# Softmax sums of an attention stage sent by DMA through a thin tile for their reciprocal

### Which function is being tuned?

```python
x = x + 0.5 * swiglu(rms_norm(x, ffn1_norm), ...)
h = rms_norm(x, mix_norm); u = h @ w_in        # fourier 512 | q 8x64 | k 2x64 | v 2x64
f_out = fourier_mixer(u[..., :512], fnet_w, fnet_b)
a_out = gqa_attention(q, k, v, q_norm, k_norm)
x = x + concat([f_out, a_out]) @ w_out
x = x + 0.5 * swiglu(rms_norm(x, ffn2_norm), ...)
y = rms_norm(x, final_norm)
```

```python
scores = einsum('bqhgd,bkhd->bhgqk', q_blk, k) * scale
p = softmax(scores, axis=-1)
out = einsum('bhgqk,bkhd->bqhgd', p, v)
```

### What does the change do?

The softmax sums stand in one row of each accumulator. Both accumulators are now copied out whole. The sync queue writes one row of sums of each head to DRAM (`den`), reads the 1024 numbers back as a tile of 128 partitions by 8, VectorE takes its reciprocal, and the sync queue writes that to DRAM and reads it back, repeated over 64 partitions, into the halves of the two copies that held sums. In the list of tags `rcp` and `om` stand further behind `acc`. The first product of the second FFN waits for the last `om`.

```diff
@@ Schedule.attention
                     self.put("acc", s, i)
-                    pending += [("rcp", s, i, 0), None, ("rcp", s, i, 1), None, ("om", s, i)]
+                    pending += [None, None, None, None, ("rcp", s, i), None, None, None, None, ("om", s, i), None]
@@ build_program
+    den_d = nc.dram_tensor("den", [2, 1024], F32, kind="Internal").ap()
...
+        thin = sb("thin", [128, 2, 8], F32)
@@ sync_program
+                elif kind == "acc":
+                    _, s, i = tag
+                    w.wait_ge(*after("acc", (s, i, 1)))
+                    if (s, i) != (0, 0):
+                        w.wait_ge(*after("thin", (s, i - 1) if i else (0, 15)))
+                    sp.dma_start(out=den_d[0:1, 0:512], in_=osb[i % 2][64:65, :]).then_inc(*tick("sums", (s, i, 0), 16))
+                    sp.dma_start(out=den_d[0:1, 512:1024], in_=dsb[i % 2][0:1, :]).then_inc(*tick("sums", (s, i, 1), 16))
+                    w.wait_ge(*after("sums", (s, i, 1)))
+                    if (s, i) != (0, 0):
+                        w.wait_ge(*after("rcp", (s, i - 1) if i else (0, 15)))
+                    sp.dma_start(out=thin[:, 0, :], in_=den_d[0, :].rearrange("(p f) -> p f", p=128)).then_inc(*tick("thin", (s, i), 16))
+                elif kind == "rcp":
+                    _, s, i = tag
+                    w.wait_ge(*after("rcp", (s, i)))
+                    if (s, i) != (0, 0):
+                        w.wait_ge(*after("wide", (s, i - 1) if i else (0, 15)))
+                    sp.dma_start(out=den_d[1, :].rearrange("(p f) -> p f", p=128), in_=thin[:, 1, :]).then_inc(*tick("inv", (s, i), 16))
+                    w.wait_ge(*after("inv", (s, i)))
+                    sp.dma_start(out=dsb[i % 2][0:64, :], in_=den_d[1:2, 0:512].partition_broadcast(64)) \
+                        .then_inc(*tick("wide", (s, i, 0), 16))
+                    sp.dma_start(out=osb[i % 2][64:128, :], in_=den_d[1:2, 512:1024].partition_broadcast(64)) \
+                        .then_inc(*tick("wide", (s, i), 16))
@@ pool_program, om
-                    w.wait_ge(*after("rcp", (s, i, 1)))
+                    w.wait_ge(*after("wide", (s, i)))
@@ vector_program, gu
+                    if tag[2:] == (2, 0, 0, 0):
+                        w.wait_ge(*after("om", (s, 15)))
@@ vector_program, acc and rcp
-                    dve.tensor_copy(out=o[0:64, :], in_=bank(4)[0:64, :]).then_inc(*tick("acx", (s, i, 0)))
-                    dve.tensor_copy(out=d[0:64, :], in_=bank(4)[64:128, :]).then_inc(*tick("acc", (s, i, 0)))
-                    dve.tensor_copy(out=o[64:128, :], in_=bank(5)[64:128, :]).then_inc(*tick("acx", (s, i, 1)))
-                    dve.tensor_copy(out=d[64:128, :], in_=bank(5)[0:64, :]).then_inc(*tick("acc", (s, i, 1)))
+                    dve.tensor_copy(out=o, in_=bank(4)).then_inc(*tick("acc", (s, i, 0)))
+                    dve.tensor_copy(out=d, in_=bank(5)).then_inc(*tick("acc", (s, i, 1)))
...
-                    _, s, i, half = tag
-                    d = dsb[i % 2][:, 256 * half:256 * half + 256]
-                    w.wait_ge(*after("acc", (s, i, 1)))
-                    dve.reciprocal(out=d, in_=d).then_inc(*tick("rcp", (s, i, half)))
+                    _, s, i = tag
+                    w.wait_ge(*after("thin", (s, i)))
+                    if (s, i) != (0, 0):
+                        w.wait_ge(*after("inv", (s, i - 1) if i else (0, 15)))
+                    dve.reciprocal(out=thin[:, 1, :], in_=thin[:, 0, :]).then_inc(*tick("rcp", (s, i)))
```

### What did one profiled run look like?

How to read it: one execution, slowest core, us unless ns; L and a number is a source line. 1 busy time by engine, 2 the same in 40 slices (tenths; PEclk the granted TensorE clock), 3 DMA queues, 4 the chain that set the end, 5 groups by cost and what they waited for, 6 DMA issues and landing times.

```text
span 2916.5 us, 38091 instructions; the slowest of 8 cores (2908.4 to 2916.5 us)
## 1 busy us (share of the span) xinstructions
PE 2719.3 (93%) x13048; PEld 1153.7 (40%) x13048; DVE 1399.9 (48%) x1922; ACT 955.7 (33%) x1247; POOL 239.9 (8%) x273
## 2 busy tenths in 40 slices
PE   1899999889899999999989999998889998999997
PEld 1344444443322434444434444444233233444443
DVE  1443434655445754343574434357354467343436
ACT  2211111467777311111241111126778760111113
POOL 1000001130000000000010000023100011000000
PEclk9799999999999999999989999999999999999999
DMA  9202224230211060224471211261120105022202
GB/s 206 55 1 44 44 44 44 80 68 1 59 47 41 1 123 3 42 44 60 94 191 33 44 20 25 44 112 62 17 58 30 58 1 80 8 44 44 44 1 116
DMA packets 115417, 155.45 MB, mean 53 GB/s; under 512 B 41888, under 2 KB 85280, under 8 KB 114720
## 3 DMA queue, kind: packets, MB, share of 16 engines
q0 software_dynamic: 95504, 77.21, 19.2%
q1 hardware_dynamic: 19728, 75.80, 7.3%
HBM read 200.84 MB, written 29.36 MB: 79 GB/s over the span
## 4 chain that ended last, share of the span: by engine, by line
PE 89%; DVE 5%; issue 3%; DMA 2%; ACT 1%; POOL 0%; DVEq 0%; ACTq 0%; POOLq 0%
PE pp L940 21%; PE pp L921 20%; PE pp L925 20%; PE pp L804 9%; PE pp L791 5%; PE pp L882 3%; PE pp L953 2%; PE pp L817 2%; DMA arena<-ffn_w_down 2%; PE pp L779 1%; DVE hbuf L1175 1%; PE pp L848 1%; PE pp L916 1%; PE pp L859 1%; ACT junk L998 0%
## 5 line engine op out<-in xcount | busy, mean ns | idle before, releaser
L1021 ACT ACTIVATE arena<-pp 128x512 f32<-128x512 f32 x352 | 210.4, 598 | 1560.9 <-PE pp L921 1516.2
L1199 DVE TENSOR_TENSOR arena<-pp,arena 128x512 bf16<-128x512 f32 x336 | 232.5, 692 | 932.5 <-PE pp L925 930.1
L940 PE MATMUL pp<-arena 128*128 128x512 bf16 (+1 forms) x2816 | 657.0, 382 | 22.9 <-DVE xs L1214 21.5
L921 PE MATMUL pp<-hm,arena 128*128 128x512 bf16 x2688 | 646.0, 384 | 29.7 <-DMA arena<-ffn_w_down 25.0
L925 PE MATMUL pp<-hm,arena 128*128 128x512 bf16 x2688 | 636.8, 380 | 0.0
L1057 ACT ACTIVATE arena<-pp 128x1024 bf16<-128x1024 f32 x512 | 520.4, 1025 | 164.6 <-PE pp L791 99.4
L1214 DVE SCALAR_TENSOR_TENSOR xs<-pp,xs 128x512 f32<-128x512 f32 x768 | 517.4, 690 | 104.3 <-DVE xs L1214 73.5
L940 PEld LDWEIGHTS pp<-arena 128*128 128x128 bf16 (+1 forms) x2816 | 274.1, 98 | 391.7 <-issue 90.7
L921 PEld LDWEIGHTS pp<-hm,arena 128*128 128x128 bf16 x2688 | 263.6, 99 | 352.4 <-issue 46.3
L925 PEld LDWEIGHTS pp<-hm,arena 128*128 128x128 bf16 x2688 | 263.7, 98 | 319.9 <-issue 4.9
L804 PE MATMUL pp<-arena 128*128 128x512 bf16 x1024 | 306.6, 391 | 1.1 <-DVE arena L1259 0.9
(11 more groups left out here) (96 smaller groups left out, 1305.8 us busy)
## 6 DMA issues: line engine op xcount, KB each, us to landing
arena<-ffn_w_gate POOLq DMA_DIRECT2D x20, 1024.0 KB, 13.0
arena<-ffn_w_up POOLq DMA_DIRECT2D x20, 1024.0 KB, 17.7
arena<-ffn_w_down POOLq DMA_DIRECT2D x20, 1024.0 KB, 21.9
xs<-x SPq DMA_DIRECT2D x32, 512.0 KB, 11.9
y<-xs SPq DMA_DIRECT2D x32, 512.0 KB, 4.7
park<-xs SPq DMA_DIRECT2D x24, 512.0 KB, 4.5
xs<-park SPq DMA_DIRECT2D x24, 512.0 KB, 7.0
xs<-csmat SPq DMA_DIRECT2D x4, 2048.0 KB, 11.5
```

Of the source, the lines that this page charges most:

```text
L921: ins = pe.matmul(bank(q), lhsT=wg[:, d, ci * 128:(ci + 1) * 128], rhs=rhs(d), start=(d == 0), stop=(d == 7))
L940: ins = pe.matmul(bank(b), lhsT=ab[lo:128, ci, cols], rhs=wd[lo:128, ci, dh * 512:(dh + 1) * 512], start=(ci == 0), stop=(ci == n_c - 1))
L1021: act.activation(out=out, in_=bank(k % 2 * 2, 64 if half else 128), func=AF.Silu).then_inc(*tick("silu", tag[1:]))
L1199: dve.tensor_tensor(out=actb[o % 2][:, ci, :], in0=bank(k % 2 * 2 + 1), in1=silub[k % 2], op=ALU.mult) \
```

### What were the times without the change?

| what | value |
|---|---|
| time, median of 3 runs | 2916.32 us (2915.26 to 3254.85) |
| the profiled execution, its own time | 2918.1 us |
| its span on the slowest core | 2916.5 us (8 cores: 2908.4 to 2916.5) |
| TensorE matmuls (PE) busy | 2719.3 us, 93% of the span |
| VectorE (DVE) busy | 1399.9 us, 48% |
| ScalarE (ACT) busy | 955.7 us, 33% |
| GpSimd (POOL) busy | 239.9 us, 8% |
| chain that ended last | PE 89%, DVE 5%, issue 3%, DMA 2% |

### What did the forecast say?

The prediction took TensorE to be the limit in attention. From 2916 us it took 13 us of recovered waits and added 10 us for the DMA hops, about 2913 us, range 2896 to 2945.

### What happened to the run time?

Change in run time: -0.55%.

The changed kernel takes 2903.23 us (median of 7 runs, 2897.67 to 3377.7) beside 2919.77 us for the kernel before in the same comparison: a ratio of 0.9945, 95% interval 0.9933 to 0.9957. It is faster by 0.55%, some 16 us. The longest runs are executions in which the cores of a die ran at a lower clock; the ratio leaves them out.

A forecast was written before the change was run, and what follows sets the result against it.

The forecast's parts named there:

- TensorE bounds attention, and VectorE's time counts only where TensorE waits: First sequence's attention, 341 us: TensorE busy 320.9 us, VectorE 167.6; VectorE time is worth something only where TensorE waits for it.
- A full copy costs what a half copy does: Accumulator copies in attention: four half copies of about 0.69 us become two full ones of the same length, saving 1.4 us a round.
- A third of TensorE's waits comes back, 13 us: Attention: most TensorE waits are for evictions queued behind VectorE's copies and reciprocals; a third of 40 us returns, about 13 us.
- the ceiling: Attention: TensorE waits at most 20 us a sequence, 341.0 less 320.9, so at most 40 us can be gained.
- Two hops (DMA steps) of 2 to 3 us each overrun the distance to the reciprocal by 0 to 2 us, and the banks absorb it: Attention rounds: the schedule hides about 5.3 us of two hops; two banks of slack absorb most of the 0 to 2 us overrun.
- Rounds that meet the large loads wait about 5 us, twice a sequence, and are charged 10 us in all: Attention rounds colliding with the 2 MB load or twelve 512 KB loads wait longer, perhaps 5 us twice a sequence.
- The charge of 10 us: Attention: total cost added for VectorE's waits on the DMA hops, including rounds that collide with large loads, 10 us.
- The way to over 2% slower, 4 us a hop in all 32 rounds: Attention: hops of 4 us or more stall VectorE about 4 us in each round, holding TensorE; near 3030 us, chance 0.06.

### Why was the prediction right in the time and wrong in both terms?

The main cause of the outcome: before the change TensorE stalled in attention because the emptying of its two filler banks stood behind a block of VectorE work at the end of a round, 4.6 us long in the one measured. The change cuts the block to 1.2 us, which is worth 19.4 and 22.1 us a sequence (on one core, attention 390.2 and 390.9 us before, 370.8 and 368.8 with the change's VectorE work and order but without its DMAs). The DMAs give back about half, 8.9 and 10.7 us: with them it is 379.7 and 379.5.

- **TensorE bounds attention, and VectorE's time counts only where TensorE waits.** Right: 145 us of VectorE went and 16 us of the kernel's time with it.
- **A full copy costs what a half copy does.** Right: 0.69 us both. The prediction took 150 us off VectorE in all; it was 145.
- **A third of TensorE's waits comes back, 13 us.** This step failed, by its size. Without the DMAs 41 us came back over both sequences, more than the 40 us that had been called the ceiling. TensorE's idle time in attention fell from 23.7 and 23.4 us to 9.6 and 7.9, which is 29 us, over half of it. The other 12 us are busy time, which the ceiling left out: TensorE's busy time fell with the waits (in the output-projection stage of the changed kernel from 100.4 to 98.3 us, with the granted clock up from 0.98 to 1.00). And the waits did not ask for all of the change: the old work in the new order took off 12.8 and 14.2 us of attention, the full copies alone 11.8 and 14.1, the reciprocals alone, cut to 4 of their 256 columns, 10.7 and 13.5. With any of the three the output-projection stage is down from 103.9 to within 1.4 us of its best, 98.0. Among the Fourier channel products, where a bank is filled by four small matmuls, the stall follows the block: 4.6 us of block, 4.84 of stall; 2.9 to 3.1 and 3.16 to 3.34 with one remedy alone; 1.2 and 1.48 with all.
- **Two hops (DMA steps) of 2 to 3 us each overrun the distance to the reciprocal by 0 to 2 us, and the banks absorb it.** The banks did absorb it, but both sizes in it were wrong, and that the overrun came out near is luck. The hops were cheaper: with no load in the way the thin tile was there 3.3 us after the copies, not 4 to 6. And the distance hid less. The reciprocal stands four steps behind the copies, 5.3 us, but VectorE does not go by the steps: it has only a few emptyings to do in between, and in most rounds it reached the reciprocal 0 to 3 us after the copies. So it stood still in fifteen rounds of sixteen, 1.9 us in the mean of the fourteen that met no large load and up to 3.6. On the core where this was measured, the input-projection, position and output-projection stages are within 0.4 us of those without the DMAs. "DMA: Bandwidth & Descriptors" of the Trainium skill, in its section on the anatomy of one DMA, puts the fixed cost of one issued by GpSimd at about 2.0 us. The 4 KB ones here, from the sync queue, landed in 1.6 us (the read of the thin tile) and 1.4 us (its write) at the median.
- **Rounds that meet the large loads wait about 5 us, twice a sequence, and are charged 10 us in all.** There were two such rounds a sequence, and both waits were longer: 7.5 to 11.4 us beside the 2 MB load, and 9.2 to 13.1 us behind eight of the 512 KB loads. But only the first cost something everywhere. Beside the 2 MB load and the 1 MB and 512 KB loads that GpSimd issues, the two DMA steps took 8.66 and 7.00 us on the slowest core, and not about 3 together, and the channel products took 6 us a sequence longer; with that round's reciprocal moved 8 steps further the stage fell from 55.0 to 49.2 us. The second falls in the output projection, whose banks are filled by larger matmuls: the stage stayed at 98.0 us for waits up to 10.7 us, and took 98.2 to 101.7 for the longer ones, on some cores. No run took these waits out alone. The same page, in its section on queues, rings and completion order, says that each DMA engine takes descriptors in ring order; the trace agrees, in that the sums, issued on the sync queue behind the 2 MB load, were done about when it landed (743.7 and 743.8 us).
- **The charge of 10 us.** It was 20: 12 us from the round beside the 2 MB load, over both sequences, and 8 from a term that was missing, the last round. Behind it VectorE has no slack, and its wait of 3.3 us for the thin tile costs 3.4 and 5.0 us; with the last round alone spared, the end stage fell from 49.7 to 46.4 us.
- **The way to over 2% slower, 4 us a hop in all 32 rounds.** It did not come: waits of 4 us and more came in two rounds of sixteen on the core measured, and only in one of the two did TensorE regularly stand still for them.

Both terms were too small, the gain by 28 us and the charge by 10. The errors have opposite signs, so the net is off by less than the larger of them: forecast at 3 us, it is 22 in the attention of the core measured and 16 in the kernel's time. That the time fell in the range is in part luck. The slowest core sets the time, and that takes something off: on the 8 cores attention (both sequences) lasted 781 to 783 us before and 759 to 767 after. The gain is 20 us in the mean, but 15 from slowest to slowest, as the two rounds that collide do not cost the same everywhere (the channel products took 53.7 to 57.6 us, the output projection 98.0 to 101.7). Between the two attentions the core measured is 1.7 us slower than before (1030.4 against 1028.7 us; over the 8 cores 1028.0 to 1031.1 against 1028.6 to 1029.0); no run looked into that.

### What carries over to other kernels?

Where an in-order engine empties the buffers of the engine that bounds, look at the longest block ahead of an emptying, not at its busy share; reordering alone may do it, and here it brought two thirds of what the change could without its DMAs (attention 377 us, against 391 before and 370) and more than the change as made (380). When work is moved to a chain of DMAs, take the wait for it out of that engine's order until the chain has surely ended, above all beside a large load and at the end of a stage where nothing is left to hide it. A distance in the schedule hides nothing if the waiting engine has little work in it. Three remedies of one stall do not add up: try each alone.

### What was not expected of the hardware?

- A copy from an accumulator bank of 64 partitions by 512 lasts 681 to 694 ns, one of 128 partitions by 512 lasts 681 to 691: halves cost twice.
- A reciprocal of 128 x 256 float32 takes 1739 ns, of 128 x 8 202 ns, of 128 x 4 about 0.18: it is the columns that are paid, at some 6.2 ns each ((1739 - 202) / 248), against 1.35 ns a column for a whole copy (691 / 512).
- 2 KB of sums written 3 us behind the issue of a 2 MB load were waited for 8.66 us, and behind eight loads of 512 KB for 7.4 to 11.7 us; unhindered, the same write was waited for 1.2 to 1.4 us.
